# Which engine makes the diagonal of the negated mean in the last layer norm: ScalarE or VectorE

## The diff under test

VectorE makes `mean_diag` as a product of the negated unit matrix with a scalar for each row, directly behind the aggregation and ahead of the centring of the right half. ScalarE no longer makes it, and its next instruction is the square root.

```diff
             act.wait_ge(mean_made, 1)
-            act.wait_ge(minus_ident_made, 1)
-            act.activation(mean_diag, minus_ident, ACT.Identity, scale=mv[:, 2, 0, 0:1]).then_inc(mean_diag_made, 1)
             act.activation(vareps[:, 2, 0, :], mv[:, 2, 0, 1:2], ACT.Sqrt, bias=root_of[:, 0:1]).then_inc(deviation_made, 1)
...
             dve.wait_ge(mean_made, 1)
+            dve.wait_ge(minus_ident_made, 1)
+            dve.tensor_scalar(mean_diag, minus_ident, mv[:, 2, 0, 0:1], None, ALU.mult).then_inc(mean_diag_made, 1)
             centred(0, 512, 1024, "P4")
             dve.wait_ge(deviation_made, 1)
             link(dve.reciprocal(rstd[:, 2, 0, :], vareps[:, 2, 0, :]))
```

## The program it belongs to

```python
def _layer_norm(x, g, b):
    xf = x.astype(jnp.float32)
    mu = jnp.mean(xf, axis=-1, keepdims=True)
    var = jnp.mean(jnp.square(xf - mu), axis=-1, keepdims=True)
    return ((xf - mu) * lax.rsqrt(var + LN_EPS) * g + b).astype(x.dtype)
...
        ff = _sq_relu_mlp(x, w_ff1[l], w_ff2[l])
        x = _layer_norm(DEEPNORM_ALPHA * x + ff, ln3_g[l], ln3_b[l])
```

## Baseline

| | |
|---|---|
| median of three runs | 395.81 us (395.8 to 396.47) |
| the profiled execution | 396.35 us, its span 394.5 us |
| granted TensorE clock over the span | 0.997 of full speed |
| busy: PE, DVE, ACT, POOL | 388.7, 347.4, 263.5, 80.6 us |
| chain that ended last, by engine | PE 96%, DVE 2%, DMA 1% |

### Its profile

One profiled execution on the slowest core, in us unless ns is written; L12 is line 12 of the kernel. 1 busy time (PEld: TensorE's weight loads), 2 busy tenths in 40 slices (PEclk: granted clock), 3 DMA queues, 4 the chain that ended last, 5 costly groups with the idle time before them and its releaser, 6 DMA issues.

```text
span 394.5 us, 5663 instructions
## 1 busy us (share of the span) xinstructions
PE 388.7 (99%) x2092; PEld 331.2 (84%) x2092; DVE 347.4 (88%) x450; ACT 263.5 (67%) x349; POOL 80.6 (20%) x79
## 2 busy tenths in 40 slices
PE   8999999999999999999999999999999999999995
PEld 5888888888988888889988888888888888888883
DVE  5599596899989786969798898999999999999997
ACT  5667478746554738447683658888888777788741
POOL 2049400037870204000004400000000000000003
PEclk9999999999999999999999999999999999999998
DMA  8997737743756182563728465777777777777102
GB/s 282 380 367 264 252 112 258 245 179 108 221 205 210 46 299 89 203 211 126 234 104 316 141 212 140 235 218 243 232 225 214 226 232 232 231 228 231 25 2 106
DMA packets 25313, 79.70 MB, mean 202 GB/s; under 512 B 1766, under 2 KB 3398, under 8 KB 21190
## 3 DMA queue, kind: packets, MB, share of 16 engines
q1 hardware_dynamic: 22592, 74.98, 55.0%
q0 software_dynamic: 2160, 3.93, 5.7%
q10 hardware_dynamic: 534, 0.43, 0.4%
HBM read 78.28 MB, written 1.05 MB: 201 GB/s over the span
## 4 chain that ended last, share of the span: by engine, by line
PE 96%; DVE 2%; DMA 1%; issue 0%; ACT 0%; DVEq 0%
PE bank L1665 17%; PE bank L1666 16%; PE bank L1667 16%; PE bank L2050 13%; PE bank L1724 13%; PE bank L1728 7%; PE bank L2057 7%; PE bank L1876 2%; PE bank L1671 1%; DMA raw<-in_lead 1%; PE bank L1830 1%; DVE X L1619 1%; PE bank L1863 0%; DVE stats L1610 0%; PE bank L1929 0%; PE bank L1978 0%
## 5 line engine op out<-in xcount | busy, mean ns | idle before, releaser
L1070 DVE TENSOR_TENSOR w_lo<-raw,w_hi 128x2048 fp32r<-128x2048 f32 x30 | 70.6, 2359 | 6.9 <-ACT w_hi L647 6.9
L647 ACT CAST w_hi<-raw 128x2048 fp32r<-128x2048 f32 x32 | 60.7, 1912 | 12.9 <-PE bank L1667 11.1
L2050 PE MATMUL bank<-actA,w_hi 128*128 128x512 f32 x224 | 55.4, 390 | 0.0
L2050 PEld LDWEIGHTS bank<-actA,w_hi 128*128 128x128 f32 x224 | 42.0, 188 | 8.7
L610 POOL DMA_DIRECT2D raw<-in_w_ff x15 | 13.2, 877 | 156.1 <-DMA raw<-in_w_ff 156.1
L1665 PE MATMUL bank<-w_hi,actB 128*128 128x512 f32 x107 | 42.6, 398 | 0.0
L1666 PE MATMUL bank<-w_lo,actB 128*128 128x512 f32 x107 | 41.8, 391 | 0.0
L1667 PE MATMUL bank<-w_hi,actB 128*128 128x512 f32 x107 | 41.8, 390 | 0.0
L1724 PE MATMUL bank<-actA,w_hi 128*128 128x512 f32 x156 | 38.3, 392 | 0.0
L1665 PE MATMUL bank<-w_hi,actA 128*128 128x512 f32 x96 | 38.0, 395 | 0.0
L1667 PE MATMUL bank<-w_hi,actA 128*128 128x512 f32 x96 | 37.5, 390 | 0.0
(11 more groups left out here) (255 smaller groups left out, 871.8 us busy)
## 6 DMA issues: line engine op xcount, KB each, us to landing
raw<-in_w_ff SPq DMA_DIRECT2D x32, 1024.0 KB, 5.5
raw<-in_w_in SPq DMA_DIRECT2D x10, 1024.0 KB, 6.9
raw<-in_w_xkv SPq DMA_DIRECT2D x8, 1024.0 KB, 5.0
raw<-in_w_mix_o SPq DMA_DIRECT2D x4, 1024.0 KB, 4.9
raw<-in_w_xq SPq DMA_DIRECT2D x4, 1024.0 KB, 5.1
raw<-in_w_xo SPq DMA_DIRECT2D x4, 1024.0 KB, 5.0
raw<-in_w_ff POOLq DMA_DIRECT2D x15, 256.0 KB, 5.2
raw<-in_lead SPq DMA_DIRECT2D x6, 384.0 KB, 5.4
```

The lines of the kernel that those rows point to most:

```text
L647: act.copy(dst, half_view(u)).then_inc(hi_done, 1)
L1070: dve.tensor_tensor(dst, half_view(u), hi_part.bitcast(f32), ALU.subtract).then_inc(lo_done, 1)
L2050: pe.matmul(b[:, :].rearrange("p (h s) -> p h s", h=2), hi[:, k, m * P:(m + 1) * P], actA[:, :, k, :], start=k == 0, stop=False, skip_grou ...
```

## A guess before measuring

VectorE was taken to bound the tail, with TensorE's path later by about 0.1 us; 390.56 plus 0.13 to 0.24 plus 0.67 made about +0.1 us. Forecast 395.9 us, range 395.4 to 396.5: no measurable change.

## Timing with the edit

The kernel needs nearly the same time, 0.17% more.

The changed kernel takes 396.85 us (median of 19 runs, 396.27 to 397.15) against 396.09 us for the kernel before (19 runs, 395.8 to 396.58): the ratio is 1.0017, with a 95% interval of 1.0010 to 1.0023, so it is slower by 0.4 to 0.9 us. That is a small loss, but a clear one, and above the range forecast.

A forecast was written before the change was run, and what follows sets the result against it.

The forecast's parts named there:

- VectorE sets the pace in the tail: At the kernel's end the chain of waits runs through VectorE's instructions; the left half's last scaling starts at 391.33 us.
- the diagonal delays the centring by 0.13 to 0.24 us: On VectorE ahead of the centring: the added 128x128 operation lasts 0.22 us, overlaps by 0.09, delays what follows 0.13 to 0.24.
- The sum: Left half's last scaling at 391.36 to 391.47 us, 0.03 to 0.14 later than before; in total about +0.1 us, 0.02%.
- the ways to slower that the forecast named: Added operation doesn't overlap and the later right store pushes the left's back: 0.24 us, 396.05 us; beyond that only scatter.
- TensorE's product starts earlier and the left half no longer waits for it: Last product in the tail starts some 0.18 us earlier, ends near 391.11, so VectorE's left half no longer waits.
- VectorE had waited for TensorE's product by about 0.1 us, as forecast: Before the change, at the left half's last scaling, TensorE's path is later than VectorE's own by about 0.1 us.
- the 0.03 to 0.14 that had been worked out for it: Left half's last scaling on VectorE starts 0.03 to 0.14 us later: 390.56 plus 0.13 to 0.24 plus 0.67.

## Looking back

### Why the prediction was wrong

The main cause: VectorE's new 128x128 product took 0.69 us instead of about 0.2 to 0.3, because GpSimd was adding beta to another quarter of the output at that moment, and VectorE's product, which reads and writes SBUF, did not get done until GpSimd's addition ended. The kernel became slower by a ratio of 1.0017 (interval 1.0010 to 1.0023, 0.4 to 0.9 us), where a change of +0.1 us was forecast.

- **The forecast: VectorE sets the pace in the tail, and whatever is put ahead of the centring delays the end.** Right. The last chain of the changed kernel runs through VectorE's diagonal, centring, reciprocal and scalings, and through no other engine after the aggregation.

- **The forecast: the diagonal delays the centring by 0.13 to 0.24 us, sized by an instruction of the same shape that took 0.22 us.** This is the step that failed. The centring started 0.86 us after the start of the aggregation instead of 0.24, a delay of 0.62 us. The row that served as the price was taken at 379.6 us, when GpSimd was idle. At the diagonal's place GpSimd's addition runs from 388.95 to 390.21. With that addition left out, the same product took 0.29 us and the centring was 0.20 us later than before, in the forecast range: the price was right for an idle GpSimd, and the neighbour was overlooked. The sum had no term for a wait on another engine's instruction, nor had the ways to slower that the forecast named.

- **What shows that the neighbour is the cause, and not the form of the instruction.** When GpSimd's addition was started later, 0.14 us ahead of the diagonal instead of 0.66, the diagonal took 1.21 us and the kernel 397.55. With the addition at either place the diagonal ended 0.09 us after GpSimd did, and the centring started 0.01 us after GpSimd's end. With the negated unit matrix read from PSUM, beside the same addition, the diagonal took 0.35 us, so the scalar for each row isn't what costs; eight products of this form in the kernel before, with GpSimd idle, took 0.29 us each.

- **Why a neighbour can hold it.** The Trainium skill, page "SBUF — State Buffer", section "Who interferes with whom", says that VectorE and GpSimd share one pair of SBUF ports, that a `tensor_scalar` or copy in a two-port mode takes it, and that whichever of the two engines issues first keeps it for its whole instruction while the other is fully blocked. The two ends, GpSimd's at 390.21 and VectorE's at 390.30 in the changed kernel, 390.99 and 391.08 with the later addition, agree with it. The Trainium skill, page "VectorE: DVE Perf Modes", section "Why PSUM operands drop a tier", says that an operand in PSUM excludes the two-port mode; the 0.35 us of the product with its input in PSUM, done while GpSimd still ran, agrees. Neither the ports nor the mode can be seen in a trace; the blocking and its end can.

- **The forecast: TensorE's product starts earlier and the left half no longer waits for it.** Half right. TensorE's product ended 1.84 us behind the start of the aggregation before the change (390.19 + 1.10 - 389.45) and 2.14 us behind it after (390.40 + 1.10 - 389.36), so it came later, not earlier, by 0.30 us. But VectorE was delayed more: its scaling of the left half started 0.24 us behind the product's end, in its turn behind the right half's.

- **The sum.** The tail from the aggregation to VectorE's last instruction grew from 2.76 to 3.24 us, by 0.48 and not by 0.62: before the change VectorE had waited for TensorE's product by about 0.1 us, as forecast (the left half's scaling started 0.77 us behind the right half's, after the change 0.67), and that slack was used up. With the addition left out the tail grew by 0.07 us, inside the 0.03 to 0.14 that had been worked out for it; with the source in PSUM by 0.14. The forecast of 395.9 us also started from the median of three runs, 395.81, where 19 runs gave 396.09: of the 0.95 us between it and the 396.85 measured, 0.28 lie in the starting point and not in the change.

- **What stays open.** The kernel without the addition and the kernel with the source in PSUM both had a ratio of 1.0005, with intervals (0.9996 to 1.0015 and 0.9989 to 1.0021) too wide to show by time alone that the loss is gone; that rests on their traces. The 0.2 us between the 0.48 of the trace and the 0.67 of the ratio lies within the interval, and its cause is not known. Each GpSimd instruction met here reads and writes SBUF; no run shows whether one that only writes would hold VectorE as well.

- **It could have been read from the kernel before.** There a 128x128 copy of VectorE took 0.23 us at 73.5 us, with GpSimd idle, and 0.82 us at 111.7 us, beside GpSimd, ending 0.08 us after it. And the timeline of the tail showed GpSimd's addition from 389.04 to 390.30, over the place where the diagonal was to go. ScalarE had made the diagonal in 0.40 us beside that same addition.

### What to carry to other kernels

Before moving an operation to VectorE, look at what GpSimd does in the stretch where it will run, and take its price from a row with the same neighbour; here a product, a copy and operations with two inputs, all on tensors in SBUF, lasted until GpSimd's instruction ended (the diagonal 0.69 and 1.21 us instead of 0.29). A record that is several times longer than others of its form, with no wait ahead of it, may be such a case if its end follows the end of another engine's instruction; moving or leaving out that neighbour decides it. Where the two must run side by side, leave the work on ScalarE (0.40 us here) or give VectorE its input from PSUM (0.35 us).

### What the runs showed of the hardware

Not every instruction of VectorE was held. The aggregation took 0.21 us beside GpSimd's addition and 0.21 with the addition left out. The centring of a bank in PSUM, with gamma as one more input in SBUF, took 0.76 us beside the addition in the kernel before and 0.75 behind it in the changed kernel.

Nor are only operations with one input held. In the kernel before two operations with two SBUF operands, of 128x128, lasted 0.82 and 0.88 us beside GpSimd and ended about 0.15 us behind a GpSimd instruction each (110.60 and 111.53); such an operation took 0.29 us with GpSimd idle (timeline):

```profile
73.20 0.29 DVE L1193 TENSOR_TENSOR qk<-gla 128x128 f32<-128x128 f32 x1
...
109.70 0.90 POOL L567 TENSOR_TENSOR qk<-gla,qk 128x256 f32<-128x256 f32 x1
109.93 0.82 DVE L1198 TENSOR_TENSOR qk<-qk,gla 128x128 f32<-128x128 f32 x1
...
110.79 0.88 DVE L1199 TENSOR_TENSOR qk<-gla 128x128 f32<-128x128 f32 x1
```

The hold also goes the other way. GpSimd's instruction of L567, 0.74 us at its shortest, lasted 2.80 us when it started at 104.76, 0.20 us behind a VectorE operation of 2048 columns with two SBUF operands that ended at 106.85; it ended 0.71 us behind that, close to its length alone.

In the kernel with the later addition TensorE idled 2.34 us before its last product, which took 1.44 us instead of 1.10. The windows of its trace (us, busy us of each engine with counts, then the granted TensorE clock, DMA share, GB/s):

```profile
391.00:391.50 0.50, 0.32 (x1) 0.30 (x2) 0.50 (x2) 0.00 (x0) 0.00 (x0) 1.00 0.00 0
391.50:392.00 0.50, 0.50 (x2) 0.00 (x0) 0.46 (x3) 0.00 (x0) 0.00 (x0) 0.80 0.22 86
392.00:392.50 0.50, 0.50 (x1) 0.00 (x0) 0.50 (x1) 0.00 (x0) 0.00 (x0) 0.50 1.01 385
```

The granted clock fell to 0.50, the 1.2 GHz level, while the product ran. In the kernel before it fell too, to 0.79 in the stretch from 391.5 to 392.0, but there the product had ended at 391.29. So the delay ahead of the last product cost more than itself: with 1.10 us the product would have ended at 392.28, ahead of the 392.52 at which VectorE was due to scale the left half (391.85 + 0.67, an estimate); that scaling started at 392.66.
